# Attention pieces of a hybrid decoder layer, placed on another list of ticks among the projection blocks of the first stage

### What is the reference?

```
q = apply_rope(q); k = apply_rope(k)
scores = einsum('bnqhgd,bnkhd->bnhgqk', q blocks, k bands) * 64 ** -0.5      # blocks of 128, 16 heads
m = maximum(scores.max(-1), sink);  e = exp(scores - m)
probs = e / (e.sum(-1) + exp(sink - m));  out = einsum(probs, v band)
...
xbc = silu(causal_depthwise_conv(xbc, conv_w, conv_b))                        # width 4, 3072 channels
y   = ssd_chunked(xs, dt, a_neg, bm, cm)                                      # scan over chunks of 128 tokens
```

### What does the change do?

The list of ticks at which a unit's scores stand is written by hand. Seven units now stand at ticks 1, 3, ... 13 (odd), ten at 16, 19, 23, 27, 30, 34, 38, 41, 45 and 49, and fifteen at 52, 54, ... 80 (even). Everything else of a unit follows at the same distances (+3, +5, +6). Before, five stood in ticks 0 to 13, fifteen in 14 to 50, and twelve in 52 to 87 (at 53, 55, 58, 60, 63, 66, 68, 71, 73, 76, 79 and 81). Where units stand two ticks apart, `maxima(n)` comes ahead of `normed(n - 2)` on DVE, so `ast` gets a third buffer and `maxima(n)` waits for `normed(n - 3)`.

```diff
-        ast = [A.lo_alloc([128, 6, 4], F32) for _ in range(2)]
+        ast = [A.lo_alloc([128, 6, 4], F32) for _ in range(3)]
...
-        SC_TICK = {X0 + 1 + (13 * n) // 5: n for n in range(4 * NT)}
+        SC_TICK = {X0 + t: n for n, t in enumerate(list(range(1, 14, 2)) + [16 + (11 * i) // 3 for i in range(10)] + list(range(52, 82, 2)))}
+        assert len(SC_TICK) == 4 * NT
...
-                    a_ = ast[n % 2]
+                    a_ = ast[n % 3]
...
-                    if n >= 2:
-                        e.wait_ge(s_paux_dve, paux.freed(("pv", n - 2)))
+                    if n >= 3:
+                        e.wait_ge(s_paux_dve, paux.freed(("pv", n - 3)))
```

### What did one profiled run look like?

One profiled execution on the slowest core, in us unless ns is written; L12 is line 12 of the kernel. 1 busy time (PEld: TensorE's weight loads), 2 busy tenths in 40 slices (PEclk: granted clock), 3 DMA queues, 4 the chain that ended last, 5 costly groups with the idle time before them and its releaser, 6 DMA issues.

```text
span 2427.0 us, 33857 instructions; the slowest of 8 cores (2413.7 to 2427.0 us)
## 1 busy us (share of the span) xinstructions
PE 2294.4 (95%) x12050; PEld 1094.5 (45%) x12050; DVE 1096.7 (45%) x1659; ACT 638.4 (26%) x1074; POOL 639.4 (26%) x681
## 2 busy tenths in 40 slices
PE   5979999999899999999999999999999999999995
PEld 3435444444455544444444444444444444444442
DVE  4685777677799711211133341322322322325546
ACT  3324545556577711010111100000000000002332
POOL 0450000010288711111124212012022021125565
PEclk8989999999899999999999999999999999999997
DMA  9324304132312243444475264334444334363403
GB/s 237 126 72 74 66 12 79 36 70 53 61 41 41 47 94 70 79 78 80 77 165 124 51 122 84 73 70 76 81 73 84 70 70 87 70 116 59 87 18 122
DMA packets 34180, 193.72 MB, mean 80 GB/s; under 512 B 4064, under 2 KB 6496, under 8 KB 15072
## 3 DMA queue, kind: packets, MB, share of 16 engines
q0 software_dynamic: 23360, 154.94, 35.1%
q1 hardware_dynamic: 10656, 36.61, 4.6%
HBM read 336.89 MB, written 8.39 MB: 142 GB/s over the span
## 4 chain that ended last, share of the span: by engine, by line
PE 84%; DVE 9%; issue 3%; ACT 2%; POOL 1%; DMA 0%; DVEq 0%; SPq 0%; ACTq 0%; POOLq 0%
PE pb L576 49%; PE pb L938 12%; PE pb L584 11%; PE pb L742 4%; DVE arena L1343 2%; PE pb L631 1%; DVE arena L1366 1%; DVE arena L1619 1%; PE pair L671 1%; DVE arena L1458 1%; PE pair L669 1%; PE pb L622 1%; DVE arena L1386 1%; DMA arena<-xq 0%; PE pb L681 0%
## 5 line engine op out<-in xcount | busy, mean ns | idle before, releaser
L576 PE MATMUL pb<-arena 128*128 128x512 bf16 x5632 | 1224.6, 379 | 7.5 <-ACT arena L1291 3.9
L576 PEld LDWEIGHTS pb<-arena 128*128 128x128 bf16 x5632 | 551.1, 98 | 675.3 <-issue 14.7
L584 PE MATMUL pb<-arena 128*128 128x512 bf16 (+1 forms) x1760 | 407.9, 388 | 19.6 <-DVE arena L1343 13.3
L938 PE MATMUL pb<-arena 128*128 128x512 bf16 x1408 | 305.2, 379 | 7.9 <-DVE arena L1651 6.7
L584 PEld LDWEIGHTS pb<-arena 128*128 128x128 bf16 x1760 | 171.0, 100 | 221.9 <-issue 46.5
L1276 ACT ACTIVATE arena<-pb 128x512 f32<-128x512 f32 x88 | 52.2, 597 | 785.5 <-DVE pb L1630 785.5
L1611 DVE TENSOR_TENSOR arena<-pb,arena 128x512 f32<-128x512 f32 x224 | 154.8, 691 | 224.9 <-PE pb L938 151.9
L938 PEld LDWEIGHTS pb<-arena 128*128 128x128 bf16 x1408 | 137.3, 98 | 175.9 <-issue 11.7
L1630 DVE TENSOR_TENSOR pb<-pb,arena 128x512 f32<-128x512 f32 x120 | 83.7, 699 | 265.2 <-PE pb L576 264.7
L1366 DVE SCALAR_TENSOR_TENSOR arena<-arena 128x1024 f32<-128x1024 f32 x132 | 169.6, 1285 | 41.5 <-ACT arena L1058 31.4
L1875 POOL TENSOR_TENSOR arena<-arena 128x512 f32<-128x512 f32 x88 | 111.0, 1263 | 235.2 <-ACT arena L1276 235.2
(11 more groups left out here) (205 smaller groups left out, 2079.9 us busy)
## 6 DMA issues: line engine op xcount, KB each, us to landing
arena<-w_in POOLq DMA_DIRECT2D x52, 1024.0 KB, 8.7
arena<-w_gate POOLq DMA_DIRECT2D x22, 1024.0 KB, 8.9
arena<-w_up POOLq DMA_DIRECT2D x22, 1024.0 KB, 8.3
arena<-w_down POOLq DMA_DIRECT2D x20, 1024.0 KB, 8.5
arena<-xq SPq DMA_DIRECT2D x4, 2048.0 KB, 15.5
arena<-xpq SPq DMA_DIRECT2D x4, 2048.0 KB, 9.8
arena<-w_ssd_br POOLq DMA_DIRECT2D x8, 1024.0 KB, 8.2
arena<-w_o POOLq DMA_DIRECT2D x8, 1024.0 KB, 12.7
```

The costliest lines, as they stand in the source:

```text
L576: ins = e.matmul(out=bk[:, 0:MW], lhsT=wb[:, k, cb * 128:(cb + 1) * 128], rhs=src[:, k, tg * MW:(tg + 1) * MW], start=(k == 0), stop=(k == ...
L584: ins = e.matmul(out=bk[:, 0:b - a], lhsT=wb[:, k, cb * 128:(cb + 1) * 128], rhs=src[:, k, a:b], start=(k == 0), stop=(k == KC - 1))
L938: ins = e.matmul(out=bk[:, 0:MW], lhsT=wdn[cp][0][:, k, cb * 128:(cb + 1) * 128], rhs=ACTT[:, ring + k, tg * MW:(tg + 1) * MW], start=(k = ...
```

### How long did it take before?

| what | value |
|---|---|
| time, median of 3 runs | 2428.74 us (2427.42 to 2846.66) |
| the profiled execution's own time | 2428.59 us |
| its span on the slowest core (core 5) | 2427.0 us |
| spans of the 8 cores | 2413.7 to 2427.0 us |
| PE busy, whole span | 95% |
| DVE, ACT, POOL busy | 45%, 26%, 26% |

### What was predicted before the run?

PE's waits (29.1 us) and slow clock (12.7) between 208 and 640 us were taken as all the change could reach. -1.3 - 8.7 + 4.0 - 2.0 = -8.0 us on 2428.6 gave 2420.6, rounded 2421; range 2414 to 2426, chance 0.45.

### Faster or slower?

About level: a run takes 0.23% less time than it did.

The changed kernel takes 2423.52 us (median of 23 runs, 2420.36 to 2830.33), the kernel before 2428.71 (23 runs in the same comparison). The ratio is 0.9977, 95% interval [0.9969, 0.9986]: 5.6 us less, with 3.4 to 7.5 in the interval. That is well within 2%, 2.5 us above the forecast of 2421.0 and inside its range. The profiled execution took 2422.91 us, with a span of 2421.4 on the slowest core (core 1) and 2413.1 to 2421.4 on the eight. Executions in which one die or both ran at a lower granted clock are left out of all ratios; they are the reason for the high maximum, and for medians of some experiments that lie above what the ratio says.

The account below looks back on a forecast made before the run.

Parts of the forecast that it names:

- three mechanisms: PE's waits: state step for its copy; third claim on the ring in even ticks; even-tick scores two ticks after the last.
- The third `ast` buffer at 0: On DVE: the third buffer removes nothing by itself, only lets maxima run ahead of an earlier unit's normed; cost 0.
- Ticks 1 to 14: 208 to 272 us, seven odd units: tick 8's wait goes, tick 3's 1.7 us stays, no new wait; -1.3 us.
- Ticks 15 to 51: 272 to 471 us, ten units, maxima and normed never in one tick: waits 8.0 us against 16.7, so -8.7.
- two third claims: New waits behind the tokens' claim on the ring: values at tick 16, 2.2 us; turned outputs at tick 22, 3.4.
- Ticks 52 to 87: 471 to 640 us, fifteen even units: waits of scores on exps and of values, 13.2 us against 9.2, so +4.0.
- The pairs 52 to 56, 60 and 66 cost nothing: Late stretch: scores at these ticks add no wait, since dt, sums or exponents fill PE.
- Clock: Slow-clock loss falls from 12.7 to perhaps 10.7 us, nine long waits becoming seven: -2.0, between +14 and -8.
- A: Rival, chance 0.24: larger gain, 2409 us; DVE is early, PE late at every third claim, so those waits shrink.
- B: Rival, chance 0.16: no gain, 2429 us; waits only change places, claims at 16, 22, 63 and 69 cost 4 each.
- C: Rival, chance 0.10: slower, 2433 us; late even scores cost 1.28 us per two-tick distance, deciding from about 1.1 a pair.
- D: Rival, chance 0.05: 2435 us; fourteen small gaps in the late stretch each let the clock fall, 1.4 us a fall.

Follow-up runs that it names:

- x1_early: Only the new list's first seven units (ticks 1 to 13), units 7 to 31 at the old ticks, three small buffers; ratio 1.0008 to the kernel before.
- x5_late: Only the new list's late units (17 to 31, at 52 to 80), units 0 to 16 at the old ticks; ratio 1.0009 to the kernel before.
- x2_claims: Changed kernel with values of unit 5 and turned outputs of units 4 to 7 one tick later; median 2416.4 us, ratio 0.9944 to the kernel before.
- x7_exps_first: Changed kernel with exps ahead of the first tap and the tanh in ACT's tick; median 2433.3 us, ratio 1.0010 to the kernel before.
- x3_odd: Changed kernel with late units at odd ticks 53 to 81, exponents at their old ticks; median 2426.4 us, ratio 0.9988 to the kernel before.

### Why the prediction came out as it did

The forecast of 2421.0 was 2.5 us under the measured time, and its range held it. The sign and the three mechanisms are borne out; one step failed, and two terms were sized for the wrong thing.

- **The third `ast` buffer at 0.** No row of after shows PE waiting through it. It is not quite 0: x1_early and x5_late have it with the middle's units at the old ticks, and where a normed stands right ahead of a maxima, maxima begins 0.35 us behind the start of normed's last instruction instead of 0.53, and one wait of 1.72 us for the copy becomes 1.53. The new table has such a pair in the middle in tick 16 alone, so little of it is in the 5.6 us.
- **Ticks 1 to 14, forecast -1.3.** Tick 8's wait is gone. Tick 3's is 1.7 to 1.9 us on some cores and 3.4 on others in both kernels (four cores with 3.4 before, two after), and the profiled cores happen to be one of each. Over the eight cores the stretch's waits fall from 3.7 to 2.2 us, -1.5.
- **Ticks 15 to 51, forecast -8.7 (8.0 us left of 16.7).** Measured 7.9 us in 8 waits, 9.2 from start to start, so -7.5. The two third claims were forecast at 2.2 and 3.4 and took 2.25 and 3.22. The waits for copies took 0.9 instead of 2.4. That no tick of this stretch has both a maxima and a normed is wrong for tick 16 (values of unit 5, scores of unit 7); it is even, so no taps stand behind them. The turned outputs of tick 51 were missed: they stand one tick behind the values of unit 15 and wait 0.97 us for their normed.
- **Ticks 52 to 87, forecast +4.0 (13.2 us left of 9.2).** Measured 11.4 us in 12 waits, 13.3 from start to start. The sum is near because an error cancels, and this is the step that failed: "The pairs 52 to 56, 60 and 66 cost nothing", with 2.4 us each at 62 and 68. The exponents of ticks 60 and 66 wait 1.44 us for a bank that ACT frees last in the tick before; PE then reaches the scores of 62 and 68 that much later and finds 0.56 and 0.64. That the errors cancel isn't pure luck: the exps of tick 61 begin 14.8 us behind the end of tick 59's projection in the kernel before and 14.6 in the changed one, and PE is held until they are done, by one wait or by two. I had followed the scores against exps alone, and not the ring for the exponents. L670's total is therefore 4.7, where I said 9 with two near 2.4. The others: 0.43 for 0.55 (0.59 from start to start), 1.34 for 1.45 at tick 58, 1.89 for 1.75 at 63 and 69. The 0.35 of ticks 64 and 70 are too short to be listed as waits, but from the start of the projection to the scores it is 3.76 and 3.75 us instead of 3.45, so 0.3 each; with them the start to start sum is 13.9.
- **Clock, forecast -2.0.** The mean of eight cores from 208 to 610 us goes from 0.979 to 0.985, which read as time is 2.5 us. But it is no even 2: the four cores at 0.95 behind 452 us had 4.5 to 6.2 us of time to win there, the others next to none, and the metric is the slowest core. I took the share on core 5 for one of all cores. The limit that I put between 1.12 and 1.96 us of wait isn't borne out either: on core 5 of before a wait of 1.30 us is followed by a projection of 5.30, and one of 1.72 by one at full speed (see also the last section).
- **The end of the stage at 0.** The start of tick 87's projection moved by 5.2 us in the mean of the eight cores (630.2 to 624.9), the first matmul behind the barrier by 5.5 (644.7 to 639.3), the first long row behind the scan (L576, in the changed kernel L577) by 4.8 (830.3 to 825.6). The barrier costs the same, as said.
- **The sum.** Waits over the eight cores: -1.7 - 7.2 + 4.2 = -4.7 from start to start, near the 5.2 to 5.5 at the stage's end, so only 0.5 to 0.8 is left for the clock in the mean, less than its 2.5 by the share; part of the slow clock lay where PE would have waited (last section). Of the difference of the medians above 3.3 us came from the mean of all cores and 2.2 from the slowest core's distance to it. Why 4.8 us at that row of the one profiled run are 3.3 in the mean over all runs was not settled; between single runs such a difference is usual here.

Of the rivals, A fell: the third claims cost the full 2.25 and 3.22 us, and x2_claims, which has neither, takes 2416, where A said 2409. B's claims of 4 us each did not come. C is out at 0.43 us a pair against the 1.1 from which it decides. D is out: behind the regular gaps of 0.43 us the projections run at full speed (3.63 and 3.62), the granted clock from 560 to 610 us, where the gaps stand, is 1.00 on all eight cores, and that of the whole stretch 0.99 on the profiled core where it was 0.96. The Trainium skill tells of a kernel whose clock swings because PE idles briefly between groups of matmuls again and again (TensorE: Matmul & The Clock Gate, A second HAM failure mode: psum-queue depth-cycling); this trace does not agree with it for gaps of 0.43 us some 9.5 us apart.

### What carries over to other kernels?

When pieces of work are laid among the ticks of a pipeline, their spacing matters less than whom they meet: look in each tick for three claims on a ring of two banks, and for a claim whose bank another engine frees as the last job of its tick. Two such meetings undone gave 8.1 us of mean span, and moving the late units and the exponents apart 11.0, where the new table itself had given 3.3. Follow every claimant between two waits, since the first one to meet a late engine pays and the next finds less; and before a piece is put ahead in its engine's order, add up who waits for what it pushes back (x7_exps_first lost 8.9 us so).

### What had not been expected of the hardware

- A wait's length does not tell what the clock does behind it. On core 1 of the changed kernel 3.22 us was followed by a projection at full speed (3.62) and 2.25 us by one of 5.14; on core 2 it was the other way round, 6.07 behind 3.22. In x3_odd 4.42 us was followed by 5.07 and 4.34 by 6.17.
- The same program has cores at 0.95 and cores at 0.99 over 188 us, in one execution with nearly the same waits (7.8 and 7.8 to 8.1 us from tick 54 to 87). A change that takes long waits away can so help the slowest core twice; this pair of kernels alone shows it.
- Tick 3's wait is 1.7 to 1.9 or 3.4 us. The scores behind it start 11.1 to 11.3 us after the second half of those of tick 1 on all eight cores of both kernels: where the projections ahead ran slow (8.72 us for two instead of 7.07 on core 5 of before), the wait is the shorter one. Lost clock and a wait for another engine can stand for each other, so the missing share of the clock can overstate what it costs.
